# Attended outputs summed by token, output-gate tiles in the recurrent stage, recurrent states read in column strips

**Profiler page.** One profiled execution on the slowest core, in us unless ns is written; L12 is line 12 of the kernel. 1 busy time (PEld: TensorE's weight loads), 2 busy tenths in 40 slices (PEclk: granted clock), 3 DMA queues, 4 the chain that ended last, 5 costly groups with the idle time before them and its releaser, 6 DMA issues.

```text
span 2479.1 us, 27583 instructions
## 1 busy us (share of the span) xinstructions
PE 2059.4 (83%) x9920; PEld 1194.7 (48%) x9920; DVE 1141.8 (46%) x2232; ACT 371.3 (15%) x774; POOL 806.1 (33%) x598
## 2 busy tenths in 40 slices
PE   8999999999889998777777777777777777799986
PEld 6777765655677776222222222223223332246844
DVE  4000110100574138866767676756655555434701
ACT  2000011011441002111111111111111111111111
POOL 0000000000000006655556465636554554444430
PEclk9999999999667999999999999999999999999997
DMA  7799868686422329999999999999999999999997
GB/s 265 276 405 412 333 259 312 250 320 208 178 77 98 136 101 417 421 421 421 421 421 422 421 421 422 421 421 401 422 421 422 421 411 421 421 397 389 422 390 268
DMA packets 141219, 860.60 MB, mean 347 GB/s; under 512 B 16465, under 2 KB 17170, under 8 KB 54962
## 3 DMA queue, kind: packets, MB, share of 16 engines
q0 software_dynamic: 85248, 612.41, 59.9%
q1 hardware_dynamic: 55282, 244.40, 25.7%
q10 hardware_dynamic: 576, 2.36, 0.3%
HBM read 849.67 MB, written 9.44 MB: 347 GB/s over the span
## 4 chain that ended last, share of the span: by engine, by line
DMA 43%; PE 32%; issue 7%; DVE 6%; POOL 5%; ACT 3%; SPq 3%; POOLq 0%; ACTq 0%; DVEq 0%
DMA aT<-in_vt,big 18%; DMA wring<-in_vt,big 11%; PE ps L1213 8%; PE ps L927 6%; PE ps L811 5%; DMA big<-in_vt,big 5%; DMA big<-in_kT 4%; POOL big L508 3%; DVE big L1596 3%; DMA big<-in_u,big 2%; DMA big<-in_v 2%; PE ps L941 2%; PE ps L845 1%; PE ps L1094 1%; SPq L352 1%
## 5 line engine op out<-in xcount | busy, mean ns | idle before, releaser
L1596 DVE CUSTOM_DVE_ANT_0 big<-big 128x2048 f32<-128x2048 f32 x288 | 660.2, 2293 | 224.2 <-DMA big<-in_u,big 193.6
L508 POOL DMA_INDIRECT big<-in_u,big x288 | 432.5, 1502 | 408.0 <-DVE big L1578 174.7
L1213 PE MATMUL ps<-aT,wring 128*128 128x512 f32 x816 | 381.2, 612 | 120.3 <-DMA aT<-in_vt,big 120.3
L1213 PE MATMUL ps<-wring 128*128 128x512 f32 x816 | 376.1, 605 | 116.9 <-DMA wring<-in_vt,big 116.9
L1213 PEld LDWEIGHTS ps<-aT,wring 128*128 128x128 f32 x816 | 150.3, 193 | 347.7 <-issue 193.0
L1213 PEld LDWEIGHTS ps<-wring 128*128 128x128 f32 x816 | 148.7, 191 | 340.5 <-issue 194.1
L1213 PE MATMUL ps<-big,wring 128*128 128x512 f32 x416 | 196.9, 617 | 69.8 <-DMA big<-in_vt,big 69.8
L734 ACT ACTIVATE wring<-ident,big 128x128 f32<-128x128 f32 x256 | 101.9, 400 | 937.7 <-PE ps L1213 933.0
L516 POOL DMA_INDIRECT aT<-in_vt,big x114 | 152.7, 1339 | 207.1 <-PE ps L1213 144.6
L478 POOL DMA_DIRECT2D big<-in_s x8 | 4.5, 570 | 656.1 <-PE ps L955 635.0
L927 PE MATMUL ps<-aT,wring 128*128 128x288 f32 x768 | 207.0, 425 | 5.4 <-ACT big L586 4.4
(11 more groups left out here) (316 smaller groups left out, 2038.8 us busy)
## 6 DMA issues: line engine op xcount, KB each, us to landing
big<-in_kT SPq DMA_DIRECT2D x128, 512.0 KB, 5.8
big<-in_v SPq DMA_DIRECT2D x128, 512.0 KB, 5.6
wring<-in_w_in SPq DMA_DIRECT2D x48, 1024.0 KB, 7.4
wring<-in_w_out SPq DMA_DIRECT2D x16, 1024.0 KB, 4.9
big<-in_w_ple SPq DMA_DIRECT2D x9, 1024.0 KB, 15.7
wring<-in_w_pq SPq DMA_DIRECT2D x8, 1024.0 KB, 7.0
wring<-in_w_ple SPq DMA_DIRECT2D x7, 1024.0 KB, 8.7
big<-in_u,big POOLq DMA_INDIRECT x288, 20.2
```

Source lines behind the costliest of these rows:

```text
L508: pool.indirect_dma_start(uring[j % UR], None, A["u"], bass.IndirectOffsetOnAxis(ap=eidx[:, j:j + 1], axis=0)).then_inc(u_in[j % UR], 16)
L1213: mm = pe.matmul(ps[:, 4 * t + c, :], diag[:, j % 4, :], vring2[j % VR][:, c * 512:(c + 1) * 512], start=(j % P == 0), stop=(j % P == P - ...
L1596: dve.tensor_tensor_reduce(prod, uring[j % UR], cnat[:, tile_of(j), :], 1.0, 0.0, ALU.mult, ALU.add, hid[:, j:j + 1]).then_inc(u_read, 1)
```

**Timings so far.**

| what | us |
|---|---|
| time, median of 3 (2473.26 to 2478.26) | 2477.92 |
| the profiled execution's own time | 2480.74 |
| its span in the profile | 2479.1 |
| TensorE (PE) busy | 2059.4 |
| VectorE (DVE) busy | 1141.8 |
| ScalarE (ACT) busy | 371.3 |
| GpSimd (POOL) busy | 806.1 |
| 40 to 300 us: waits of PE for key pages (16 times) | 14.8 |
| 300 to 645 us: waits of PE for value pages (9 times) | 15.2 |

**Task.**

```python
def layer(x, ...):
    a = rmsnorm(x, g_mix)
    qg, kg, vg, rg, zg, qm, km, vm = jnp.split(a @ w_in, points, axis=-1)
    log_a = jax.nn.log_sigmoid((zg @ w_gate_up + b_gate)) / GLA_TAU
    # gated recurrence, 4 heads; each request has a state of its own:
    #   S = exp(b_end) * S + k^T v,  o = q exp(b) S + ...
    o_g, s_new = gla_recurrence(qg * GLA_DK ** -0.5, kg, vg, log_a, gla_state)
    o_g = rmsnorm(o_g, g_gla_out) * jax.nn.silu(rg)          # rg: the output gate
    # block attention, 8 heads; a request picks its best blocks of 2048 past
    # tokens (16 pages of keys, 16 of values) and attends to them and its own tokens
    o_m = moba_fn(qm, km, vm)
    h = x + jnp.concatenate([o_g, o_m], axis=-1) @ w_out
    h = h + peer_ffn(rmsnorm(h, g_ffn), ...)                 # 16384 experts, 128 rows per token
    h = h + jax.nn.sigmoid(h @ w_ple_gate) * (p @ w_ple_proj)
    return h, km, vm, s_new
```

**Modification.** Every request's attended rows are masked by head on VectorE (`attended`, before on ScalarE), and one product per half of the heads (`own_heads`, before eight small ones) adds them by token into one bank over all requests; they are turned and copied once behind the loop. Two recurrence tiles stand in a turn of the attention loop instead of three, in two weight slots instead of three, with PSUM banks 3 and 0 in alternation; the loop has one turn more, and the last six output-gate tiles run in turns 2 to 7 of the recurrent stage, in bank 2, with `Silu` behind it. There a request's state is multiplied with the masked queries of all heads in four column strips of 256 columns (before: eight products of 4 columns), which add over the requests and are turned once. The buffers move: key pages in four groups of four instead of two, value pages in three instead of two, the decayed products into weight slots 2 and 3; the first `w_out` tiles wait for those slots. The new-token values go to another column strip for each half. The diff, cut to its core (`spread`, `ofrequest` are masks loaded from HBM):

```diff
-GT3 = (NIN - NMO) // DB
+NGL = NIN - NMO
+LATE_TILES = 6
...
-        cumb, dist_e, eq, ek, qs, ks = chunk[0:6]
+        cumb, dist_e, eq, ek = chunk[0:4]
+        late23 = wring[:, 2:SLOTS, :].rearrange("p s w -> p (s w)")
+        qs, ks = (late23[:, i * GH * N:(i + 1) * GH * N].rearrange("p (h n) -> p h n", n=N) for i in range(2))
...
+        kpage = ([big[:, r * 1024:(r + 1) * 1024] for r in range(6)] + [states[:, r, :] for r in (1, 2)] +
+                 [kflat[:, r * 1024:(r + 1) * 1024] for r in range(8)])
+        vmflat = big[:, VM * N:VM * N + 2 * 1024]
+        vpage = ([kflat[:, r * 1024:(r + 1) * 1024] for r in range(8)] + [vmflat[:, r * 1024:(r + 1) * 1024] for r in range(2)] +
+                 [states[:, r, :] for r in (1, 2)])
...
-        vbank = (0, 1, 2, 3, 0, 1, 0, 3, 4, 5, 0, 3)
+        vbank = (0, 1, 2, 3, 0, 1, 4, 5, 3, 0, 4, 5)
+        gbank = [(3, 0)[n % 2] for n in range(NGL - LATE_TILES)] + [2] * LATE_TILES
+        place = [n if n < 8 else VG + n - 8 if n < 16 else RG + n - 16 for n in range(NGL)]
...
+            def gla_weights(n):
+                if n < 2:
+                    sp.wait_ge(w_slots_free, NMO + n + 1)
+                else:
+                    sp.wait_ge(gproj_free, n - 1)
+                sp.dma_start(wring[:, n % 2, 0:WT], A["w_in"][n, :, :]).then_inc(gproj_in[n % 2], 16)
...
+            moba_weights(1, 0)
             sp.wait_ge(const_in, 16 * NCONST)
+            sp.wait_ge(sq_added, 1)
+            k_pages(0, 0)
+            moba_weights(1, 1)
+            k_pages(1, 1)
+            moba_weights(1, 2)
+            moba_weights(1, 3)
             sp.wait_ge(z_done, 1)
-            k_pages(0, 0)
-            k_pages(1, 1)
+            k_pages(2, 2)
+            k_pages(3, 3)
...
                 v_pages(4 * b + 3)
+                gla_weights(2 * b + 4)
                 if b + 1 < DB:
                     v_pages(4 * b + 4)
-                if b + 2 < DB:
-                    gla_weights(b + 2, 1)
+                    v_pages(4 * b + 5)
+                gla_weights(2 * b + 5)
                 if b + 1 < DB:
-                    v_pages(4 * b + 5)
-                if b + 2 < DB:
-                    gla_weights(b + 2, 2)
-            sp.wait_ge(gproj_free, NIN - NMO + GT3)
-            sp.dma_start(pdist, A["pdist"]).then_inc(late_in, 16)
+                    v_pages(4 * b + 6)
...
+            for n in range(NGL - LATE_TILES + 2, NGL):
+                gla_weights(n)
+            for k in range(SLOTS):
+                if k < 2:
+                    sp.wait_ge(gproj_free, NGL - 1 + k)
+                if k == 2:
+                    sp.wait_ge(lev_mm, len(LEVELS) + 2)
+                    sp.wait_ge(pt_mm, MH)
+                    sp.wait_ge(pq_s, MH)
+                    sp.wait_ge(vb_done, DB)
+                sp.dma_start(wring[:, k, 0:WT], A["w_out"][k, :, :]).then_inc(w_in[k], 16)
...
-            def attended_out(b):
-                act.wait_ge(pv_done, b + 1)
-                act.wait_ge(rden_done, b + 1)
-                act.activation(so[:, 0:512], ps[:, 6, :], ACT.Copy, scale=small[:, 18:19]).then_inc(so_out, 1)
-                act.activation(so[:, 512:1024], ps[:, 7, :], ACT.Copy, scale=small[:, 18:19]).then_inc(so_out, 1)
...
-            act.activation(proj[:, RG:RG + 8, :], proj[:, RG:RG + 8, :], ACT.Silu).then_inc(silu_done, 1)
...
+                if m >= MH - LATE_TILES:
+                    gla_out(2 * MH + m)
             prompt_copies(MH - 1)
+            act.wait_ge(gbank_free, 2 + NGL)
+            act.activation(proj[:, RG:RG + 8, :], proj[:, RG:RG + 8, :], ACT.Silu).then_inc(silu_done, 1)
...
-            def gla_tile(b, j, second):
+            def gla_tile(n, second):
                 if not second:
-                    pe.wait_ge(gproj_in[j], (b + 1) * 16)
-                    pe.wait_ge(gbank_free, b * GT3 + j + 1)
+                    pe.wait_ge(gproj_in[n % 2], (n // 2 + 1) * 16)
+                    if n < NGL - LATE_TILES:
+                        pe.wait_ge(gbank_free, n + 1)
+                    else:
+                        pe.wait_ge(gbank_free, n + 2)
+                        pe.wait_ge(lev_out, 3)
...
             def own_heads(b):
                 pe.wait_ge(so_out, 2 * b + 2)
-                pe.wait_ge(sot_out, b + 1)
-                for h in range(MH):
-                    mm = pe.matmul(ps[:, 1, TS + h * TQ:TS + (h + 1) * TQ], so[:, h * DH:(h + 1) * DH], fold[:, h * TQ:(h + 1) * TQ], start=True, stop=True)
+                for c in range(2):
+                    mm = pe.matmul(ps[c * TS:(c + 1) * TS, 1, :], spread[:, 28 - b * TQ:60 - b * TQ], so[:, c * 512:(c + 1) * 512],
+                                   start=(b == 0), stop=(b == DB - 1), tile_position=(0, c * TS), skip_group_check=True)
                 mm.then_inc(sot_mm, 1)
...
+            for b in range(-1, DB):
                 nxt = b + 1
-                gla_tile(nxt, 0, 0)
-                own_scores(nxt)
-                block_sums(nxt)
+                more = nxt < DB
+                gla_tile(2 * nxt, 0)
+                if more:
+                    own_scores(nxt)
+                    block_sums(nxt)
+                if b >= 1:
+                    own_heads(b - 1)
                 if b >= 0:
                     values(b, 0)
-                gla_tile(nxt, 0, 1)
-                masks_back(nxt)
+                gla_tile(2 * nxt, 1)
+                if more:
+                    masks_back(nxt)
                 if b >= 0:
                     values(b, 1)
-                gla_tile(nxt, 1, 0)
-                row_maxima(nxt)
+                gla_tile(2 * nxt + 1, 0)
+                if more:
+                    row_maxima(nxt)
                 if b >= 0:
                     values(b, 2)
-                gla_tile(nxt, 1, 1)
-                maximum_back(nxt)
+                gla_tile(2 * nxt + 1, 1)
+                if more:
+                    maximum_back(nxt)
                 if b >= 0:
                     values(b, 3)
-                gla_tile(nxt, 2, 0)
-                turn(nxt)
-                if b >= 0:
-                    own_heads(b)
-                gla_tile(nxt, 2, 1)
-            values(DB - 1, 0)
-            values(DB - 1, 1)
-            pe.wait_ge(gbank_free, 1 + NIN - NMO)
+                if more:
+                    turn(nxt)
...
-                for j in range(8):
-                    pe.matmul(ps[:, 3, j * TQ:(j + 1) * TQ], gstate[b % 2][:, (j // 2) * GDV + (j % 2) * P:(j // 2) * GDV + (j % 2 + 1) * P],
-                              qe[:, j // 2, b * TQ:(b + 1) * TQ], start=True, stop=True)
+                for h in range(GH):
+                    pe.matmul(ps[h * TS:(h + 1) * TS, 3, 0:GDV], qeb[b % 2][:, h * TS:(h + 1) * TS], gstate[b % 2][:, h * GDV:(h + 1) * GDV],
+                              start=(b == 0), stop=(b == DB - 1), tile_position=(0, h * TS), skip_group_check=True)
...
+                tile = 2 * MH + m if m >= MH - LATE_TILES else None
                 prompt_scores(m)
+                if tile:
+                    gla_tile(tile, 0)
                 request_state(m)
                 if m:
                     prompt_values(m - 1)
+                if tile:
+                    gla_tile(tile, 1)
                 level(m + 1)
...
+            pe.wait_ge(snat_out, 1)
+            for c in range(2):
+                mm = pe.transpose(ps[:, 3, 256 + c * P:256 + (c + 1) * P], snat[:, c * P:(c + 1) * P], ident[:, :])
+            mm.then_inc(snat_mm, 1)
...
+            def attended(b):
+
+                dve.wait_ge(pv_done, b + 1)
+                dve.wait_ge(rden_done, b + 1)
+                if b:
+                    dve.wait_ge(sot_mm, b)
+                for c in range(2):
+                    dve.scalar_tensor_tensor(out=so[:, c * 512:(c + 1) * 512].rearrange("p (h k) -> p h k", k=DH),
+                                             in0=ps[:, 6 + c, :].rearrange("p (h k) -> p h k", k=DH), scalar=small[:, 18:19],
+                                             in1=ofhead[:, 4 * c:4 * c + 4].rearrange("p (h o) -> p h o", o=1).broadcast_to([P, 4, DH]),
+                                             op0=ALU.mult, op1=ALU.mult).then_inc(so_out, 1)
...
-            def heads_out(b):
-                dve.wait_ge(sot_mm, b + 1)
-                dve.tensor_copy(proj[:, OT + 8:OT + 16, bass.ds(T + b * TQ, TQ)],
-                                ps[:, 1, TS:2 * TS].rearrange("p (h t) -> p h t", t=TQ)).then_inc(sot_out, 1)
...
+            attended(DB - 1)
+            dve.wait_ge(sot_mm, DB)
+            dve.tensor_copy(onat, ps[0:2 * TS, 1, :]).then_inc(onat_out, 1)
+            dve.wait_ge(onat_mm, 1)
+            dve.tensor_copy(proj[:, OT + 8:OT + 16, T:N], ps[:, 2, 0:MH * TS].rearrange("p (h t) -> p h t", t=TS)).then_inc(sot_out, 1)
...
+                dve.tensor_tensor(qeb[b % 2].rearrange("p (h t) -> p h t", t=TS), qe[:, :, :],
```

(136 more changed lines are left out.)

32 lines of the change are left out of this document (12 added, 20 removed).

**Effect.** New time over old: 0.9655, so faster.

The changed kernel takes 2390.96 us (median of 4, 2389.18 to 2392.77) against 2476.97 us of the kernel before beside it: a ratio of 0.9655, 95% interval 0.9638 to 0.9672. Its profiled span is 2390.2 us.

A forecast was written before the change was run, and what follows sets the result against it. TensorE was taken to set the time until the recurrent stage, with the expert stage waiting for transfers. 2478 - 80 + 42 = 2440, less a few microseconds for the moved gate function: 2436 us, range 2405 to 2466.

The forecast's parts named there:

- Two terms of the sum: Whole kernel: 80 us gained up to the recurrent stage, and 42 us lost in that stage.
- the third group of value pages: Attention loop: three groups in flight should save most of the 15 us that TensorE waits for value pages.
- the step that failed most: Recurrent stage: turns with a tile take 20 us, 7 us more for each of six turns, 42 us lost.
- the state products in strips: Recurrent stage: strip products take back some 2 us per request.
- The gain ahead of the recurrent stage: Everything up to the recurrent stage: 80 us gained, after about 5 us added for turning attended rows once.
- turn of about 29 us: Attention loop: a turn should fall from 40.7 to about 29 us.
- the products' own time: Attention loop: wide head products and new-token products sharing time save about 1 us each per request, 15 us in all.
- the page waits: Ahead of the recurrent stage: more value-page and key-page groups save 20 us of TensorE waits together.
- The strongest way to a slower kernel: Recurrent clock stays half, six turns cost 15 us more each; value pages limit attention gain to 20 us: near 2490 us.
- The output projection and the experts: Behind the recurrent stage: the output projection and the expert stage, which waits for transfers, keep their times.

**Why the prediction was wrong, point by point.**

The direction was right, and so was the main mechanism: the tiles gain more in the attention loop than they cost in the recurrent stage, where they raise the clock. Two terms of the sum were mis-sized, both to the same side, so that 42 us were forecast and 86 measured, and the third group of value pages, counted as a gain, gave nothing.

**The main cause.** Projection work left a loop in which TensorE had hardly any free time and went where it had some: six output-gate tiles came out of the attention loop and its small products became wide ones, so that its turn fell from 40.7 to 28.6 us, and the tiles cost little in the recurrent stage because they filled waits and raised the granted clock there. With the six tiles run ahead of that stage, and all else as in the changed kernel, it took 2423.74 us instead of 2390.96: placing them there is worth 33 us. The tiles save 45.5 us ahead of the stage, lengthen its loop by 22.5 us and shorten the value products behind it by 7.5 us. In a turn of 14.7 us a tile takes 8.1 us of TensorE and all else 6.0, at a granted clock of 1.00. Without a tile all else took 11.3 of 12.9 us at 0.63 before, and 8.1 to 9.8 of 12.8 us at 0.63 to 0.77 with the tiles moved out, where TensorE stood idle for the remaining 3.1 to 4.7 us.

**What the recurrent stage costs: the step that failed most.** The prediction let a turn with a tile take 20 us, 7 more than before, for six turns: 42 us. Five of the six took 14.7 or 16.35 us, close to the 16 us that the prediction itself had worked out for the full clock: 11.4 us more than the same turns before, 2.3 each. Their clock went nearly wholly up, not part of the time: 0.9 to 1.0, where it was mostly 0.63 before and 0.63 to 0.77 with the tiles moved out. The turn of the first tile, 26.5 us, cost 13.3 us more than before, more than the other five together: the tile waited 5.8 us for its PSUM bank, still used by a level product, a wait that the prediction did not name, and both its halves ran at a mean clock of about 0.7 (5.7 us each). No run moved this tile to another bank or turn. The rest of the loop gave back 3.6 us, the two turns ahead of the first tile only 1.1 of them (14 us each at 0.74). So the loop lost 21.1 us, and the value products and the norm behind it won 7.5, which was no term of the sum at all: 13.6 us lost in place of 42.

The Trainium skill, "TensorE: Matmul & The Clock Gate", section "What's actually happening", has the slow clock as the default, which activity releases. The trace agrees in direction: with the tiles in the turn the clock rose from 0.63 to 0.9 and more. The section "HAM oscillation — how this bites in real kernels" on the same page of the Trainium skill puts the falls down to the engine's waits. Here, with the tiles moved out, the records show no wait in 17.0 us of small value products, all at 0.50, and the same products ran at 1.00 in the changed kernel: neither the busy share nor the form of the products alone told which clock was granted. Whether the waits or the small products of the turns held the clock down is not separated by these runs. The Trainium skill's "Trainium Kernel Development and Optimization", section "Performance Expectations", calls matmul busy time a bad metric for how close a kernel is to its roofline; the recurrent stage agrees: 9.64 of 10 us were "busy" before, and five turns took in about 8 us of tile each for 2.3 us more on average.

**What the strips gave.** The prediction took some 2 us off each request for the state products in strips. On the chip they depend on the tiles: without tiles most turns last 12.9 us with either form, with TensorE waiting for VectorE, and the loop is 111.8 us with strips against 113.2 with the narrow form. With the tiles TensorE sets the turn, and the narrow form put back cost 18.6 us (2409.53 us): 1.2 us of its own per turn, and a granted clock of 0.82 that stretches the tiles.

**The gain ahead of the recurrent stage.** Forecast 80 us, measured 102.9 (15.8 in the K stage, 87.1 in the attention loop). The prediction's turn of about 29 us was right (28.6), and it did not use it: seven turns of 40.7 less 28.6 are 85 us, while the sum counted only the tiles, the products' own time and the page waits. Left out was what the small products did to their neighbour: the half tile behind them took 5.82 instead of 4.15 us. With the eight narrow head products put back at the end of the turn the kernel took 2411.28 us, 20.3 us more, of which the products' own time is about 9 us; the half tile started at a granted clock of 0.50 and took 5.6 to 7.0 us, 14 us more in the seven turns together. A short wait for the copy out of the one PSUM bank, 0.59 us per turn, also went; it was not tried by itself.

**Pages.** Three groups of value pages and four of key pages were to save 20 us together. The four groups of key pages did their part: with two groups the kernel took 2407.38 us, 14 us more by the ratios and 16 by the medians, with 14.5 us of waits, and starting them early without more room changed nothing (2406.81 us). The third group of value pages gave nothing: with two groups the kernel took 2391.29 us and still did not wait. The 15.2 us of before went for another reason. Of them 7.9 us stood at the loop's end, where the last request's first two groups were used back to back and the third could be asked for only once the first was free; now two tiles lie between its groups. The other waits were spread over the turns, and no run isolates what took any of the 15.2 us away.

**The strongest way to a slower kernel** had the clock at half level in the recurrent stage and value pages holding the loop back. The turns with a tile ran at 0.9 to 1.0 but for the first, and no wait for value pages was left. Its 2490 us do not follow from its terms either: 2478 less 20, with six times 15 added, is 2548, and 2533 with the 14.8 us of the key pages gained as well. The output projection and the experts kept their time as forecast (0.5 us more).

**What to carry to other kernels.**

Before work is moved into a stage, read there not how busy the engine is but what ends the wait last and at which clock it runs: wide matmuls put between the small ones of a stage at half clock can cost far less than their time, as here 2.3 us a turn for 8.1 us of tile, because they fill waits and speed up what stands around them. Look also at what the first of them must wait for: here it cost more than the other five. If a cycle's new length can be worked out, use that for the sum, rather than a list of removed pieces, which leaves out what the pieces did to their neighbours. Two buffers in place of three, and an early start without depth, are quick trials that show which part of a buffer change earns anything; here one ring earned some 15 us and the other nothing.

**What the runs showed of the hardware.**

- Here a run of small products left the granted clock at half for the matmuls behind it: after the tiny products of a request and eight products of 4 columns the next half tile started at 0.50 and took 5.6 to 7.0 instead of 4.15 us; with two wide products in another place it took 4.15 us in the loop's turns.
- TensorE's records can be full while the clock stays at its lower level: 17.0 us busy of 17.0 at 0.50 in the value products with the tiles moved out (692.7 to 709.7). In the changed kernel the same products took 9.5 us (669.7 to 679.2) at 1.00.
- The value products kept, to their end, the clock at which the loop ahead of them ended: 1.00 behind turns with a tile, and 0.50 behind turns without, where the last 5.7 us of the loop were at 0.50.
